# Loading four early slices of the adaptive weights side by side, into the buffer of the input projection

### What does this kernel compute?

```python
def reference(x, c, ada_w, ada_b, norm_attn_g, ...):
    cond = jax.nn.silu(c)
...
        mod = (cond @ ada_w[l] + ada_b[l])[:, None, :]
        sh_a, sc_a, g_a, sh_m, sc_m, g_m = jnp.split(mod, 6, axis=-1)
        h = rms_norm(x, norm_attn_g[l]) * (1 + sc_a) + sh_a
        p = split_cols(h @ w_in[l], IN_SPLITS)
...
        y = jnp.concatenate([ya, yb, yc, yd], axis=-1).astype(x.dtype) @ w_out[l]
        x = x + g_a * y
        h = rms_norm(x, norm_moe_g[l]) * (1 + sc_m) + sh_m
        x = x + g_m * moe_ffn(h, router_w, router_b, exp_w_gate[l], exp_w_up[l], exp_w_down[l])
    return rms_norm(x, norm_final_g)
```

### Which lines change?

Slices 2 to 5 get areas of their own in columns of `win` (the buffer of `w_in`) that the first column group does not use. So slices 0 to 5 are asked for without any wait, slice 6 when slice 0 has been read and slice 7 when slice 1 has. Column group 0 of `w_in` is asked for when slice 5 has been read (before: slice 3), group 1 straight behind it, and groups 2 to 4 when the second half of x has landed. Four semaphores of later transfers are merged with those of the four slices; their counts are adapted.

```diff
--- before.py
+++ after.py
@@ -193,7 +193,7 @@
         cum_hl = xt[0:NH, :, :].bitcast(F32R)
         cum = kcvc[0:NH, :]
         ones_t = cond_wide[0:NH, :, :].rearrange("p k n -> p (k n)")
-        s_ld2 = sem("s_ld2")
+        s_side = [sem(f"s_side{i}") for i in range(4)]
         s_post = sem("s_post")
         s_blk = sem("s_blk")
         s_hid = sem("s_hid")
@@ -204,10 +204,7 @@
         s_ft = sem("s_ft")
         s_f = sem("s_f")
         s_cum = sem("s_cum")
-        s_cumst = sem("s_cumst")
         s_moe_t = sem("s_moe_t")
-        s_moe_st = sem("s_moe_st")
-        s_moe_ld = sem("s_moe_ld")
         s_moe_c = sem("s_moe_c")
 
         s_param = sem("s_param")
@@ -239,6 +236,24 @@
         s_bias = sem("s_bias")
         s_split = sem("s_split")
 
+        AREA_COLS = {2: C_SQ, 3: C_FQ, 4: C_NQ, 5: C_DV}
+
+        def ada_area(s):
+
+            if s in AREA_COLS:
+                return win[:, :, AREA_COLS[s]:AREA_COLS[s] + SL]
+            return ada[:, s % ADA_RING, :, :]
+
+        def ada_loaded(s):
+
+            if s in AREA_COLS:
+                return s_side[s - 2], 16
+            return s_ada[s % ADA_RING], 16 * (1 if s < 6 else (s - 4) // ADA_RING + 1)
+
+        def area_freed_by(s):
+
+            return s - 6 if s < 8 else s - ADA_RING
+
         ada_v = ada_w[0].rearrange("(k p) n -> p k n", p=P)
         win_v = w_in[0].rearrange("(k p) n -> p k n", p=P)
         x_v = x[0].rearrange("(t p) d -> p t d", p=P)
@@ -290,30 +305,29 @@
 
                                 sp.wait_ge(s_tr, 8)
                             sp.dma_start(xt[:, t - 4, :], x_v[:, t, :]).then_inc(s_x[t - 4], 16)
-                    if s >= ADA_RING:
-
-                        sp.wait_ge(s_ada_used, s - ADA_RING + 1)
-                    sp.dma_start(ada[:, s % ADA_RING, :, :], ada_v[:, :, s * SL:(s + 1) * SL]).then_inc(
-                        s_ada[s % ADA_RING], 16)
-                sp.dma_start(pos_rows[:, :], nsa_cmp_pos[0].rearrange("h j d -> (h j) d")).then_inc(s_ld2, 16)
-                sp.dma_start(b1[:, :], nsa_cmp_b1[0].rearrange("h o -> o h"), allow_slow_non_contiguous=True).then_inc(s_ld2, 16)
-                sp.dma_start(w2[:, 1:3, :], nsa_cmp_w2[0].rearrange("h o d -> o h d")).then_inc(s_ld2, 16)
-                sp.dma_start(w2[:, 0, :], nsa_cmp_w2[0, 0]).then_inc(s_ld2, 16)
-                sp.dma_start(bf[:, :], fox_forget_b[0:1, :].to_broadcast([P, NH])).then_inc(s_ld2, 16)
+                    if s >= 6:
+
+                        sp.wait_ge(s_ada_used, area_freed_by(s) + 1)
+                    sp.dma_start(ada_area(s), ada_v[:, :, s * SL:(s + 1) * SL]).then_inc(ada_loaded(s)[0], 16)
+                sp.dma_start(pos_rows[:, :], nsa_cmp_pos[0].rearrange("h j d -> (h j) d")).then_inc(s_side[3], 16)
+                sp.dma_start(b1[:, :], nsa_cmp_b1[0].rearrange("h o -> o h"), allow_slow_non_contiguous=True).then_inc(s_side[3], 16)
+                sp.dma_start(w2[:, 1:3, :], nsa_cmp_w2[0].rearrange("h o d -> o h d")).then_inc(s_side[3], 16)
+                sp.dma_start(w2[:, 0, :], nsa_cmp_w2[0, 0]).then_inc(s_side[3], 16)
+                sp.dma_start(bf[:, :], fox_forget_b[0:1, :].to_broadcast([P, NH])).then_inc(s_side[3], 16)
                 for i, v in enumerate((diff_lam_q1, diff_lam_k1, diff_lam_q2, diff_lam_k2)):
-                    sp.dma_start(lam_in[:, i, :], v[0:1, :].to_broadcast([P, 32])).then_inc(s_ld2, 16)
+                    sp.dma_start(lam_in[:, i, :], v[0:1, :].to_broadcast([P, 32])).then_inc(s_side[3], 16)
 
                 sp.wait_ge(s_ada_used, N_SL)
                 for h in range(2):
-                    sp.dma_start(w1[64 * h:64 * h + 64, :, :], nsa_cmp_w1[0, h].rearrange("(j d) o -> d j o", d=HD)).then_inc(s_ld2, 16)
+                    sp.dma_start(w1[64 * h:64 * h + 64, :, :], nsa_cmp_w1[0, h].rearrange("(j d) o -> d j o", d=HD)).then_inc(s_side[3], 16)
                 sp.wait_ge(s_moe_t, 2)
-                sp.dma_start(moe_rows.rearrange("s (k p) -> (s k) p", p=P), moe_turned[:, :]).then_inc(s_moe_st, 16)
-                sp.wait_ge(s_moe_st, 16)
-                sp.dma_start(moe_perm[:, :, :], moe_rows.rearrange("s (p k) -> p s k", k=DC)).then_inc(s_moe_ld, 16)
-                sp.wait_ge(s_moe_ld, 16)
+                sp.dma_start(moe_rows.rearrange("s (k p) -> (s k) p", p=P), moe_turned[:, :]).then_inc(s_side[0], 16)
+                sp.wait_ge(s_side[0], 32)
+                sp.dma_start(moe_perm[:, :, :], moe_rows.rearrange("s (p k) -> p s k", k=DC)).then_inc(s_side[1], 16)
+                sp.wait_ge(s_side[1], 32)
                 sp.wait_ge(s_cum, 1)
-                sp.dma_start(cum_rows, cum_hl.bitcast(F32)).then_inc(s_cumst, 16)
-                sp.wait_ge(s_cumst, 16)
+                sp.dma_start(cum_rows, cum_hl.bitcast(F32)).then_inc(s_side[2], 16)
+                sp.wait_ge(s_side[2], 32)
                 for i in range(4):
                     uses = sum(1 for j in range(i, N_RT, 4) if HALVES[j][0] != CMP_TILE)
                     sp.wait_ge(s_store[i], 16 * uses)
@@ -330,8 +344,8 @@
                 for g, loads in enumerate(WIN_LOADS):
 
                     if g == 0:
-                        pool.wait_ge(s_ada_used, 4)
-                    elif g == 1:
+                        pool.wait_ge(s_ada_used, 6)
+                    elif g == 2:
                         pool.wait_ge(s_x[3], 32)
                     for dst, src, w in loads:
                         pool.dma_start(win[:, :, dst:dst + w], win_v[:, :, src:src + w]).then_inc(s_win[g], 16)
@@ -354,7 +368,7 @@
                 def ada_rows(s):
 
 
-                    pe.wait_ge(s_ada[s % ADA_RING], 16 * (s // ADA_RING + 1))
+                    pe.wait_ge(*ada_loaded(s))
                     if s >= 2:
 
                         pe.wait_ge(s_row_ev, s - 1)
@@ -362,11 +376,11 @@
                     for k in range(DC):
                         ends = dict(start=(k == 0), stop=(k == DC - 1))
                         if is_gate(s):
-                            mm = pe.matmul(bank[:, at, 0:SL], cond_wide[:, k, :], ada[:, s % ADA_RING, k, :], **ends)
+                            mm = pe.matmul(bank[:, at, 0:SL], cond_wide[:, k, :], ada_area(s)[:, k, :], **ends)
                             continue
                         for h in range(2):
                             mm = pe.matmul(bank[h * 64:h * 64 + 64, at, 0:P], cond_wide[:, k, 0:64],
-                                           ada[:, s % ADA_RING, k, h * P:(h + 1) * P], **ends)
+                                           ada_area(s)[:, k, h * P:(h + 1) * P], **ends)
                     mm.then_inc(s_ada_used, 1)
 
                 def ada_turn(s):
@@ -405,7 +419,7 @@
                     c0 = ROW_TILES[m][0]
                     if half == 0:
                         g = WIN_OF_TILE[m]
-                        pe.wait_ge(s_win[g], 16 * len(WIN_LOADS[g]))
+                        pe.wait_ge(s_win[g], 16 * len(WIN_LOADS[g]) )
                     if i >= 2:
                         pe.wait_ge((s_rt_a, s_rt_v)[i % 2], i // 2)
                     for k in range(DC):
@@ -418,7 +432,7 @@
                         ada_rows(ada_at(i))
                         if ada_at(i) > 8:
                             ada_turn(ada_at(i) - 1)
-                pe.wait_ge(s_ld2, 176)
+                pe.wait_ge(s_side[3], 192)
                 pe.transpose(bank[0:64, 0, 0:64], pos_rows[:, :], ident[0:64, 0:64]).then_inc(s_post, 1)
                 pe.wait_ge(s_moe_c, 1)
                 pe.transpose(bank[0:2 * DC, 1, 0:P], moe_cols[:, :, :].rearrange("p s k -> p (s k)"), ident[:, :]).then_inc(s_moe_t, 1)
@@ -608,7 +622,7 @@
                     dve.tensor_copy(v_tok[:, t, b * VA:b * VA + w], bank[:, 6 + i % 2, 0:w]).then_inc(s_tk_v, 1)
 
                 def lambdas():
-                    dve.wait_ge(s_ld2, 176)
+                    dve.wait_ge(s_side[3], 192)
                     link(dve.tensor_tensor(lam_in[:, 0, :], lam_in[:, 0, :], lam_in[:, 1, :], ALU.mult))
                     link(dve.tensor_tensor(lam_in[:, 2, :], lam_in[:, 2, :], lam_in[:, 3, :], ALU.mult))
                     link(dve.reduce_sum(lam[:, 0:1], lam_in[:, 0, :], AX_X))
```

### Where does the old version spend its time?

One profiled execution on the slowest core, in us unless ns is written; L12 is line 12 of the kernel. 1 busy time (PEld: TensorE's weight loads), 2 busy tenths in 40 slices (PEclk: granted clock), 3 DMA queues, 4 the chain that ended last, 5 costly groups with the idle time before them and its releaser, 6 DMA issues. The chain is left out here.

```text
span 2096.1 us, 36937 instructions
## 1 busy us (share of the span) xinstructions
PE 1814.9 (87%) x12269; PEld 1149.8 (55%) x12270; DVE 865.2 (41%) x2206; ACT 405.2 (19%) x1006; POOL 320.7 (15%) x730
## 2 busy tenths in 40 slices
PE   4899999979999997898587887997799787989970
PEld 4455548967766776454354544454455454544540
DVE  2311122157766677366353233333234323433336
ACT  1200000047665665233000000000000000000002
POOL 0200000022311101001112211211211211111210
PEclk8999999989999999999699999999999999999995
DMA  7845430032652234602199999999999999999985
GB/s 241 312 154 159 147 97 12 1 80 68 138 123 62 62 78 119 242 32 97 39 424 423 424 422 422 407 413 423 424 400 401 426 424 420 403 406 364 419 337 242
DMA packets 107397, 538.96 MB, mean 257 GB/s; under 512 B 20596, under 2 KB 49388, under 8 KB 73508
## 3 DMA queue, kind: packets, MB, share of 16 engines
q1 hardware_dynamic: 87704, 489.90, 61.2%
q0 software_dynamic: 19600, 47.83, 6.2%
HBM read 516.87 MB, written 42.28 MB: 267 GB/s over the span
## 5 line engine op out<-in xcount | busy, mean ns | idle before, releaser
L1244 DVE TENSOR_TENSOR xe_mid<-bank,gain_half 128x512 f32<-128x512 f32 x55 | 38.1, 692 | 483.9 <-PE bank L1197 482.9
L1233 PE MATMUL bank<-wd_all,act_t 128*64 128x512 f32 x880 | 202.6, 601 | 36.6 <-ACT act_t L1266 35.1
L1213 PE MATMUL bank<-y,xe_t 128*64 128x256 f32 x1600 | 189.6, 397 | 36.3 <-DMA y<-in_exp_w_up 35.7
L1250 ACT ACTIVATE act_h<-bank 128x256 f32<-128x256 f32 (+1 forms) x64 | 26.5, 414 | 956.3 <-PE bank L1213 754.5
L412 PE MATMUL bank<-y,win 128*128 128x512 f32 x480 | 209.2, 593 | 1.9 <-ACT y L469 1.9
L1213 PEld LDWEIGHTS bank<-y,xe_t 128*64 128x64 f32 x1600 | 137.5, 143 | 98.0 <-issue 56.0
L1213 PE MATMUL bank<-wg,xe_t 128*64 128x256 f32 x960 | 133.3, 439 | 51.7 <-DMA y_t<-in_exp_w_up 50.1
L1276 POOL TENSOR_TENSOR pool_idle<-ones 128x1 f32<-128x1 f32 x254 | 48.3, 190 | 764.2 <-DVE y_t L1272 631.3
L2040 ACT ACTIVATE x<-x,low 128x128 f32<-128x128 f32 (+3 forms) x224 | 148.7, 664 | 43.4 <-DVE low L2102 41.6
L412 PEld LDWEIGHTS bank<-y,win 128*128 128x128 f32 x480 | 90.7, 191 | 109.1 <-issue 106.4
L1213 PEld LDWEIGHTS bank<-wg,xe_t 128*64 128x64 f32 x960 | 90.5, 159 | 104.5 <-issue 77.7
(11 more groups left out here) (309 smaller groups left out, 2371.4 us busy)
## 6 DMA issues: line engine op xcount, KB each, us to landing
wd_all<-in_exp_w_down SPq DMA_DIRECT2D x64, 2048.0 KB, 21.5
wg<-in_exp_w_gate SPq DMA_DIRECT2D x32, 2048.0 KB, 14.7
y<-in_exp_w_gate SPq DMA_DIRECT2D x32, 2048.0 KB
y<-in_exp_w_up SPq DMA_DIRECT2D x32, 2048.0 KB
y_t<-in_exp_w_up SPq DMA_DIRECT2D x32, 2048.0 KB, 21.4
x<-in_ada_w SPq DMA_DIRECT2D x24, 1024.0 KB, 5.9
qk_rows<-x POOLq DMA_DIRECT2D x28, 512.0 KB, 3.6
x<-in_x SPq DMA_DIRECT2D x16, 512.0 KB, 9.4
```

The costliest lines, as they stand in the source:

```text
L1213: mm = pe.matmul(gate_up[buf][h * HB:(h + 1) * HB, i, 0:DF // 2], rows_of_chunk(k, full), w[:, k, h * DF // 2:(h + 1) * DF // 2], **ends)
L1233: mm = pe.matmul(bank[half * HB:(half + 1) * HB, DOWN, :], flat[:, at:at + HB], w, **ends)
```

### How long did it take before?

| | before |
|---|---|
| median of the timed runs | 2103.92 us |
| the profiled execution's own time | 2097.84 us |
| its span in the profile | 2096.1 us |
| PE (TensorE matmul) busy over the span | 87% |
| mean granted TensorE clock over the span | 0.946 |
| PE busy from 0 to 20 / 20 to 40 / 40 to 60 us | 5.76 / 11.57 / 13.92 us |
| PE busy from 60 to 80 us | 20.00 us |
| granted clock from 0 to 20 / 20 to 40 / 40 to 60 / 60 to 80 us | 1.00 / 0.83 / 0.83 / 1.00 |
| busy share of the DMA engines, 20 to 40 / 40 to 60 us | 0.84 / 0.45 |

### Did it help?

Run time went down by 0.65%.

The changed kernel takes 2085.05 us (median of 6 runs, 2080.31 to 2090.69) against 2103.49 us of the kernel before beside it (6 runs, 2101.66 to 2107.97). The ratio is 0.9935 with a 95% interval of 0.9906 to 0.9964, which is 13.7 us, between 7.6 and 19.8; the quotient of the two medians, 0.9912, lies within that interval. The profiled executions have spans of 2083.5 and 2096.1 us, 12.6 us apart. TensorE is busy for 87% of the span as before; its mean granted clock is 0.950 (before 0.946).

A forecast was written before the change was run, and what follows sets the result against it. The prediction took the loads of the adaptive weights as the bound where the change acts, with TensorE waiting 22.7 us for them. Starting the projection at about 43.5 instead of 56.6 us gave 2103.9 - 13 = 2091 us, range 2086 to 2097 us.

The forecast's parts named there:

- The slices without gaps: Early loads of the adaptive weights: slices 2 to 7, 6.3 MB at 345 GB/s, take 18 us, the last landing at 33 us.
- The 9.4 us from there to the projection: From the read of the last slice to the projection: 9.4 us stay, so it begins at about 43.5 us.
- The forecast of 39 us: Before the projection: group 0 of w_in needs some 2.1 MB behind the slices, 7 us, and lands near 39 us, in time.
- The sharing: End of the slice loads: group 0, asked for near 29.5 us, shares about 1 us, so slice 7 lands near 34 us.
- The half-clock slices: Slice matmuls before the projection: a half-clock slice, 3.50 us against 1.97 us, may cost 1 or 2 us.
- The rival: Projection's first four tiles, 27.7 us, at half clock take twice as long: 2119 us; slower by over 0.3% had chance 0.03.
- everything later follows by semaphores, so the lead reaches the end: From 56.58 us on: TensorE hardly waits and later work follows by semaphores, so the 13 us should reach the end.

### Why was the prediction right, and where it was lucky?

The forecast was 2091 us, 13 us below before; measured were 2085.05 us, and by the ratio 13.7 us (7.6 to 19.8) below before. The median lies 1 us below the forecast range of 2086 to 2097 us; the 2103.49 us of before times the ratio, 2089.8 us, lies within it. The medians stand 18.4 us apart, but the executions of one kernel scatter by 6 to 19 us, and in the profiled ones the spans differ by 12.6 us.

**The main cause.** The input projection begins at 43.92 us instead of 56.58 us, because all eight slices of the adaptive weights that the attention norm needs have been read 12.7 us earlier; the spans differ by 12.6 us. TensorE waited 13.5 us for slices behind the first, and now waits 3.4 us; the slices' matmuls give the other 2.5 us, since less of them runs at half clock.

**The slices without gaps.** The prediction had slices 2 to 7 flow at 345 GB/s from 15 us on, with slice 7 landing near 34 us. They flowed at 338 to 367 GB/s, and slice 7 was read from 34.54 us. The 9.4 us from there to the projection held to the hundredth (9.38 us). That group 0 of `w_in` would be there in time held too: it landed at 40.9 us. The forecast of 39 us doesn't follow from its own terms, since 7 us behind the 34 us of slice 7 is 41 us. Asking for group 0 still 5 us later let it hold the projection for 3.0 us and moved the start to 46.0 us, so it had 3 us of room.

**The sharing, where the prediction was lucky.** The prediction had group 0 asked for near 29.5 us, with 3.5 us of slices still to come, and priced the sharing at about 1 us. No sharing took place. Group 0 was asked for at 32.22 us, when slice 5 had been read, and its first packets moved at 34 us; the bulk of the slices was through at 32.8 us. With group 0 asked for 5 us later still, slice 7 was read at 34.60 us, no earlier. The last microsecond or two of slice 7 went to its last packets, which came at 20 to 27 GB/s from 32.85 us on, in 6.6% of the 16 engines' time, about that of a single engine; why one was behind the others was not found. The half-clock slice 4 helped to keep the two apart, since it delayed the read of slice 5 by up to 1 us (3.04 us instead of 1.97 us).

**Both parts are needed.** Where `w_in` does meet the slices it costs far more than 1 us. With the four slices loaded early but group 0 asked for after slice 3 (at 25.48 us), the projection began at 50.92 us, 7.0 us later than in the changed kernel, and at 55.94 us when group 1 followed group 0 at once. With group 0 asked for later and the ring of two buffers left alone it began at 51.76 us. The reason is the share: with group 0 after slice 3, the two queues moved 226 packets each from 31 to 34 us, of 4.1 KB for `w_in` and of 1.0 KB for the slices, so a slice that is under way when `w_in` starts gets a fifth of the rate. The Trainium skill says in "DMA: Bandwidth & Descriptors", section "Queues, rings and completion order", that each engine goes round robin between its queues packet by packet; the 226 to 226 agree with it.

**The half-clock slices.** The 1 or 2 us set aside for them did not come. Slice 4 took 3.04 us at the lower clock, but slice 7 was still on its way when slice 6 had been read (TensorE waited 0.6 us for it), and the transfers set the pace. The rival, a projection that runs its first 27.7 us at half clock, did not come either: those tiles took 27.70 us before and after.

**The step that was too simple: everything later follows by semaphores, so the lead reaches the end.** For the changed kernel it came out so, with a lead of 12.7 us at the projection, 10.3 us at the compression, 9.9 us at the experts and 12.4 us at their last matmul. But the clock can hide a smaller lead. Three kernels began the projection 4.8 to 5.7 us earlier than before and had ratios of 0.9989, 0.9993 and 0.9999, so their medians show no gain: the kernel before with group 0 asked for after slice 5; the changed kernel with group 0 asked for only near 41 us; and the four early slices with both groups of `w_in` as in the kernel before. In the profiled execution of each, the granted clock of TensorE falls to between 0.53 and 0.62 from 650 to 670 us, within the attention stretch, where the profiled execution of before holds 1.00, and the stretch takes 386.5 to 390.4 us instead of 379.7 us. That the kernel with group 0 near 41 us would show this had been forecast from the other two.

But a start near 51 us does not always end so. In the executions with a mean clock of 0.949 or more the three are 2.6, 5.0 and 7.8 us below before (5, 2 and 3 executions), so there the lead is kept, as the prediction's argument says. What differs is how many executions have a lower clock: 17 of the 32 of these three had 0.946 or less, against 18 of the 58 of before, and 1 of the 23 of the three kernels that begin at 44 to 46 us (the changed kernel, the same with group 0 asked for after slice 7, and the same with group 1 asked for when the second half of x has landed), which all have the ratio 0.9935.

**What stays open.** Whether the position of the start makes the lower clock more frequent is suggested by these counts and not shown, and no cause for it was found: TensorE was busy 19.3 to 20.0 us of every 20 us ahead of the fall in all three. The stretch with the low clock is seen in one profiled execution of each kernel, and these three were of the slower ones. There is no trace of these kernels at a higher mean clock, nor of before at one below 0.946, to show where the clock falls there.

### What carries over to other kernels?

When a chain of loads gates the first large matmul, ask for all of them at once and keep every other large transfer off the engines until they are nearly through: either alone gave less than half of the lead here. What a competing transfer takes depends on the size of its packets against yours: packets of 1.0 KB beside packets of 4.1 KB got a fifth of the bytes here. A lead of a few microseconds can be hidden by the granted clock of later stretches. So the comparison needs many executions, since single ones of one kernel differ by up to 19 us, and each time should be read beside its mean clock; one profiled execution does not stand for the kernel.

### What did the runs show of the hardware?

While two queues had work, they took turns packet by packet (226 and 226 from 31 to 34 us, with the four early slices beside an early group 0), so the bytes went 4 to 1 to the queue with packets of 4.1 KB against 1.0 KB. The granted clock of TensorE fell to 0.53 to 0.62 over 20 us in the middle of dense work in three profiled executions, where that of before held 1.00; their attention stretches were 7 to 11 us longer. And the executions of one and the same kernel differ in their mean granted clock, and in time with it: the kernel before took 2090.41 us at 0.951 and 2108.23 us at 0.941.
